# A routing table from one 256-column product per token: gate parts side by side, steps of four tokens, row one-hots on ScalarE

**Trace summary.** The page is one execution under the profiler, slowest core; times in us unless marked ns, Lnnn a source line. Parts: engine busy times, 40 slices in busy tenths (PEclk is TensorE's granted clock), DMA queues, the critical chain, the costliest instruction groups (busy, mean ns, idle before and its releaser), DMA issues. The chain is left out here.

```text
span 2893.5 us, 40246 instructions
## 1 busy us (share of the span) xinstructions
PE 2825.4 (98%) x14268; PEld 2419.7 (84%) x14268; DVE 1800.2 (62%) x3751; ACT 1055.7 (36%) x1512; POOL 851.6 (29%) x551
## 2 busy tenths in 40 slices
PE   8999999999999999999999999999999999999998
PEld 6776878888788888889999998888877787788887
DVE  6587565678687774038889987544335686454433
ACT  4324432333344444233333434323232336332222
POOL 0121202445433333458888881000020230000000
PEclk9999999999999999999999999999999999999999
DMA  4222433444445455479999995333335100232332
GB/s 153 82 88 77 138 110 106 142 133 145 138 153 196 169 180 201 148 238 358 393 381 394 392 394 215 95 102 93 97 103 133 45 30 1 81 103 95 101 96 80
DMA packets 185930, 461.27 MB, mean 159 GB/s; under 512 B 26818, under 2 KB 82626, under 8 KB 184643
## 3 DMA queue, kind: packets, MB, share of 16 engines
q1 hardware_dynamic: 158786, 358.73, 37.5%
q0 software_dynamic: 25344, 75.59, 6.7%
q10 hardware_dynamic: 1664, 25.19, 2.1%
HBM read 394.40 MB, written 65.01 MB: 159 GB/s over the span
## 5 line engine op out<-in xcount | busy, mean ns | idle before, releaser
L746 POOL TENSOR_TENSOR s_lo<-ex_raw,s_hi 128x1024 fp32r<-128x1024 f32 x96 | 242.5, 2528 | 346.8 <-ACT s_hi L732 346.8
L87 PE MATMUL cb_y<-cb_g_hi,s_hi 128*128 128x368 f32 x1024 | 337.8, 330 | 5.4 <-DVE cb_g_lo L2492 3.4
L88 PE MATMUL cb_y<-cb_g_lo,s_hi 128*128 128x368 f32 x1024 | 337.4, 330 | 0.0
L89 PE MATMUL cb_y<-cb_g_hi,s_lo 128*128 128x368 f32 x1024 | 337.4, 329 | 0.0
L87 PE MATMUL bs_ps<-x_hi,s_hi 128*128 128x512 f32 x576 | 229.0, 398 | 2.3 <-PEq L2055 2.3
L89 PE MATMUL bs_ps<-x_hi,s_lo 128*128 128x512 f32 x576 | 224.5, 390 | 0.0
L88 PE MATMUL bs_ps<-x_lo,s_hi 128*128 128x512 f32 x576 | 224.3, 389 | 0.0
L2536 POOL DMA_INDIRECT cb_rows<-in_peer_v,ex_chosen x144 | 193.1, 1341 | 70.0 <-issue 42.1
L2499 DVE SCALAR_TENSOR_TENSOR cb_totals<-cb_rows,cb_weight,cb_totals 128x1024 f32<-128x1024 f32 x142 | 181.8, 1280 | 47.2 <-DMA cb_rows<-in_peer_v,ex_chosen 45.4
L2531 POOL DMA_INDIRECT cb_units_of<-hidden,ex_chosen x144 | 192.0, 1333 | 44.8 <-issue 43.7
L87 PEld LDWEIGHTS cb_y<-cb_g_hi,s_hi 128*128 128x128 f32 x1024 | 192.9, 188 | 6.3 <-DVE s_lo L2489 3.9
(11 more groups left out here) (595 smaller groups left out, 6952.1 us busy)
## 6 DMA issues: line engine op xcount, KB each, us to landing
ex_raw<-in_peer_u SPq DMA_DIRECT2D x96, 512.0 KB, 3.6
ex_raw<-in_peer_v SPq DMA_DIRECT2D x96, 512.0 KB, 9.8
ffn_raw<-in_gu SPq DMA_DIRECT2D x82, 512.0 KB, 3.5
hidden<-up_out SPq DMA_DIRECT2D x128, 256.0 KB, 2.2
routing<-br_out ACTq DMA_DIRECT2D x8, 3072.0 KB, 9.1
cb_route<-routing SPq DMA_DIRECT2D x32, 768.0 KB, 11.3
cb_unit<-hidden SPq DMA_DIRECT2D x128, 192.0 KB, 9.8
ffn_raw<-in_down SPq DMA_DIRECT2D x42, 512.0 KB, 3.5
```

Of the source, the lines that this page charges most:

```text
L87: pe.matmul(out, w_high, x_high, start=first, stop=False, skip_group_check=skip)
L88: pe.matmul(out, w_high, x_low, start=False, stop=False, skip_group_check=skip)
L89: return pe.matmul(out, w_low, x_high, start=False, stop=last, skip_group_check=skip)
L746: eng.tensor_tensor(self.lo[:, s, :], self.raw[s], self.hi[:, s, :].bitcast(F32), ALU.subtract).then_inc(self.split, 1)
```

**Timings so far.**

- median of 3 runs: 2896.81 us (2896.3 to 2900.96)
- the profiled execution: 2895.25 us, its span 2893.5 us
- granted TensorE clock: 0.995 of full speed
- TensorE products: 2825.4 us busy, 98% of the span
- VectorE: 1800.2 us, 62%
- ScalarE: 1055.7 us, 36%
- GpSimd: 851.6 us, 29%
- products of the 72 panels: from 788.5 us to 1268.5 us of the span

**Task.**

```python
def blk(args):
    xb, eb, gb = args              # 128 tokens, their 128 experts, their gates
    ub = u_tab[eb]
    vb = v_tab[eb]
    a = jax.nn.gelu(jnp.einsum('td,ted->te', xb, ub))
    return jnp.einsum('te,ted->td', (gb * a), vb)
```

**Patch.** Only `build_routing` changes. The gates are cut into a high part (rounded to fp32r) and the low rest. VectorE makes the column one-hots for four tokens at a time, and multiplies them by the two gate parts, which stand side by side: 256 columns for a token. ScalarE makes the row one-hots as Relu(1 - |row - i|), with an Abs for each token and one Relu for the four. TensorE does one fp32r product of 256 columns per token, and VectorE adds the two halves and transposes in one reduction. Three buffers hold steps where two did. 96 steps of four tokens stand behind the first 64 of the 72 panels, one behind each even panel (counted from 0) and two behind each odd one, and the loop is written out. Row one-hots and gate parts lie in buffers of the stage that follows.

```diff
--- before.py
+++ after.py
@@ -2238,60 +2238,72 @@
 def build_routing(nc, stream, done, iota, packed, routing, load_ahead, ahead):
-    B = 8
+    B, DEEP = 4, 3
     BLOCK = TOKENS
-    steps = BLOCK // B
+    per_block = BLOCK // B
     n_blocks = DENSE // BLOCK
-    FROM = done // RING
-    TAIL = stream.n - done - n_blocks * steps
-    PER = 2 if 2 * steps % RING == 0 else 4
+    n_steps = n_blocks * per_block
+    panels = stream.n - done
+    def steps_behind(p):
+        return range(min(n_steps, 3 * p // 2), min(n_steps, 3 * (p + 1) // 2))
+    def tokens_of(n):
+        return slice(SPARSE + n * B, SPARSE + (n + 1) * B)
     with ExitStack() as ctx:
         c = Chip(nc, ctx)
-        slot = c.sb("br_slot", [P, 2, 3, B])
-        row_hot = c.sb("br_row", [P, 2, B, N_KEYS])
-        col_hot = c.sb("br_col", [P, 2, B, N_KEYS])
+        rows_hot = ahead.route[:, 1].rearrange("p b s -> p (b s)").rearrange("p (k b n) -> p k b n", k=DEEP, b=B)
+        gate_high, gate_low = ahead.prod[:, 0, :], ahead.prod[:, 1, :]
+        cols_hot = c.sb("br_col", [P, DEEP, B, 2, N_KEYS], F32R)
         block_out = c.sb("br_out", [P, 2, N_KEYS, BLOCK])
-        banks = [c.ps(f"br_bank{i}", [P, 4, N_KEYS]) for i in range(4)]
+        banks = [c.ps(f"br_bank{i}", [P, B, 2, N_KEYS]) for i in range(DEEP)]
         stream.take_banks(c, "bs")
-        S = {x: c.sem(f"br_{x}") for x in ("picked", "hots", "product", "taken", "stored0", "stored1")}
+        S = {x: c.sem(f"br_{x}") for x in ("parts", "distance", "rows", "equal", "cols", "product", "taken",
+                                           "stored0", "stored1")}
         stored = [S["stored0"], S["stored1"]]
+        hot_shape = [P, B, N_KEYS]
         with nc.Block() as block:
-            def both(eng, body, unit=None):
-                with eng.Fori(0, n_blocks // PER) as it:
-                    for o in range(PER):
-                        for step in range(steps):
-                            at = o * steps + step
-                            if unit is not None:
-                                unit(it * (PER * steps // RING) + FROM, at, False)
-                            body(it, o, step, it * (PER * steps) + at, at % 2)
-                if unit is not None:
-                    for k in range(TAIL):
-                        unit(n_blocks * steps // RING + FROM, k, True)
             @block.vector
             def _(dve):
-                dve.sem_inc(S["picked"], 2)
-                dve.sem_inc(S["hots"], 2)
-                def body(it, o, step, n, k):
-                    at = bass.ds(n * B + SPARSE, B)
-                    dve.wait_ge(S["hots"], n + 1)
-                    dve.tensor_copy(slot[:, k], packed[:, :, at]).then_inc(S["picked"], 1)
-                    dve.wait_ge(S["picked"], n + 1 + 2)
+                gates = packed[:, 2, SPARSE:]
+                dve.tensor_copy(gate_high.bitcast(F32R), gates).then_inc(S["parts"], 1)
+                dve.wait_ge(S["parts"], 1)
+                dve.tensor_tensor(gate_low, gates, gate_high, ALU.subtract).then_inc(S["parts"], 1)
+                dve.wait_ge(S["parts"], 2)
+                def cols(n):
+                    k = n % DEEP
+                    if n >= DEEP:
+                        dve.wait_ge(S["product"], n - DEEP + 1)
+                    at = slice(n * B, (n + 1) * B)
+                    high, low = cols_hot[:, k, :, 0, :], cols_hot[:, k, :, 1, :]
+                    dve.tensor_tensor(low, iota[:].unsqueeze(1).broadcast_to(hot_shape),
+                                      packed[:, 1, tokens_of(n)].unsqueeze(2).broadcast_to(hot_shape), ALU.is_equal
+                                      ).then_inc(S["equal"], 1)
+                    dve.wait_ge(S["equal"], 2 * n + 1)
+                    dve.tensor_tensor(high, low.bitcast(F32), gate_high[:, at].unsqueeze(2).broadcast_to(hot_shape),
+                                      ALU.mult).then_inc(S["equal"], 1)
+                    dve.wait_ge(S["equal"], 2 * n + 2)
+                    dve.tensor_tensor(low, low.bitcast(F32), gate_low[:, at].unsqueeze(2).broadcast_to(hot_shape),
+                                      ALU.mult).then_inc(S["cols"], 1)
+                def take(n):
+                    o, step = n // per_block % 2, n % per_block
                     dve.wait_ge(S["product"], n + 1)
-                    for b in range(B):
-                        dve.tensor_scalar(row_hot[:, k, b, :], iota[:], slot[:, k, 0, b:b + 1],
-                                          slot[:, k, 2, b:b + 1], ALU.is_equal, ALU.mult)
-                        last = dve.tensor_scalar(col_hot[:, k, b, :], iota[:], slot[:, k, 1, b:b + 1], None,
-                                                 ALU.is_equal)
-                    last.then_inc(S["hots"], 1)
-                both(dve, body)
+                    if n >= 2 * per_block:
+                        dve.wait_ge(stored[o], 16 * (n // per_block // 2))
+                    bank = banks[n % DEEP]
+                    dve.tensor_reduce(block_out[:, o, :, step * B:(step + 1) * B].rearrange("p n b -> p b n"),
+                                      bank[:].rearrange("p b h n -> p b n h"), AX.X, ALU.add).then_inc(S["taken"], 1)
+                cols(0)
+                cols(1)
+                for n in range(n_steps):
+                    if n + 2 < n_steps:
+                        cols(n + 2)
+                    take(n)
                 ahead.vector(dve, stream)
             @block.gpsimd
@@ -2301,51 +2313,65 @@
             @block.tensor
             def _(pe):
-                pe.sem_inc(S["product"], 2)
-                def body(it, o, step, n, k):
-                    pe.wait_ge(S["hots"], n + 1 + 2)
-                    pe.wait_ge(S["taken"], n + 1)
+                def step(n):
+                    k = n % DEEP
+                    pe.wait_ge(S["rows"], n + 1)
+                    pe.wait_ge(S["cols"], n + 1)
+                    if n >= DEEP:
+                        pe.wait_ge(S["taken"], n - DEEP + 1)
                     for b in range(B):
-                        last = pe.matmul(banks[2 * k + b // 4][:, b % 4, :], row_hot[:, k, b, :],
-                                         col_hot[:, k, b, :], start=True, stop=True)
+                        last = pe.matmul(banks[k][:, b].rearrange("p h n -> p (h n)"),
+                                         rows_hot[:, k, b, :].bitcast(F32R),
+                                         cols_hot[:, k, b].rearrange("p h n -> p (h n)"), start=True, stop=True)
                     last.then_inc(S["product"], 1)
-                both(pe, body, lambda g, k, ends: stream.tensor(pe, g, k))
+                for p in range(panels):
+                    stream.tensor(pe, 0, done + p)
+                    for n in steps_behind(p):
+                        step(n)
             @block.scalar
             def _(act):
-                act.sem_inc(S["taken"], 2)
+                def rows(n):
+                    k = n % DEEP
+                    if n >= DEEP:
+                        act.wait_ge(S["product"], n - DEEP + 1)
+                    hot = rows_hot[:, k].bitcast(F32R)
+                    for b in range(B):
+                        token = SPARSE + n * B + b
+                        last = act.activation(hot[:, b, :], iota[:], ACT.Abs, bias=packed[:, 0, token:token + 1],
+                                              scale=-1.0)
+                    last.then_inc(S["distance"], 1)
+                    act.wait_ge(S["distance"], n + 1)
+                    act.activation(hot, rows_hot[:, k], ACT.Relu, bias=1.0, scale=-1.0).then_inc(S["rows"], 1)
+                def store(o):
+                    act.wait_ge(S["taken"], (o + 1) * per_block)
+                    act.dma_start(routing[o].rearrange("i j s -> i (j s)"),
+                                  block_out[:, o % 2].rearrange("p j s -> p (j s)")).then_inc(stored[o % 2], 16)
+                rows(0)
+                to_store = 0
+                for p in range(panels):
+                    if p == panels - 1:
+                        ahead.scalar(act, stream)
+                    stream.scalar(act, 0, done + p, ends=True)
+                    for n in steps_behind(p):
+                        if n + 1 < n_steps:
+                            rows(n + 1)
+                    while to_store < n_blocks and 3 * p // 2 >= (to_store + 1) * per_block + 1:
+                        store(to_store)
+                        to_store += 1
                 for o in range(2):
-                    act.sem_inc(stored[o], 16)
-                def body(it, o, step, n, k):
-                    act.wait_ge(S["product"], n + 1 + 2)
-                    act.wait_ge(stored[o % 2], it * (PER // 2 * 16) + 16 * (o // 2 + 1))
-                    for i in range(2):
-                        at = step * B + 4 * i
-                        last = act.copy(block_out[:, o % 2, :, at:at + 4].rearrange("p n b -> p b n"),
```

(19 more changed lines are left out.)

**Forecast.** TensorE was taken to bound the panels: 44 us saved on products and 72 us lost waiting turn 479 us into 507 us, 28 us more, so 2925 us was predicted, between 2902 and 2948.

**After the run.** Run time went up by 2.3%.

The changed kernel takes 2965.16 us (median; 2961.79 to 2970.73), the kernel before 2898.89 us in the same comparison (2896.3 to 2903.75). The ratio is 1.0226, with a 95% interval of 1.0209 to 1.0243: slower by 66.3 us. The profiled execution took 2964.74 us, its span is 2963.0 us, and the mean granted clock 0.982.

The account below looks back on a forecast made before the run.

Parts of the forecast that it names:

- the late one-hots: Behind each odd panel, the second step's row one-hots come after the Gelu, ready at 2.7 us with handoffs.
- the price of the wait: At the second step behind odd panels, TensorE stands 2.25 us, 32 times: 72 us.
- the saving: In TensorE's token products, 256 columns take half of 512, 0.113 us, which takes 44 us off the path.
- The forecast of 14.5 us for a pair of panels with three steps: In the panels, a pair costs 10.86 + 1.36 + 2.25 = 14.5 us on TensorE.
- VectorE sets nothing here: In a pair of panels, VectorE takes 10 us, inside the period unless GpSimd's split stretches its passes.

**Why the prediction was wrong: the wait was forecast, its effect on the clock was not.**

The change made the kernel slower by 66 us (2965.2 against 2898.9 us) because ScalarE makes the row one-hots only one step ahead. Behind every odd panel TensorE does two steps, and the one-hots of the second come after that panel's Gelu. TensorE sits idle 2.04 us for them, 32 times, 65.3 us in all; and the waiting lets its clock fall, to a mean of 0.94 of full speed over the last 72 panels. Those panels took 542.4 us where they had taken 480.0. With the row one-hots made two steps ahead, and nothing else altered, the waits were gone, the clock was back at 1.00, and the kernel took 2859.8 us, 38 us less than before the change.

- **Right: the late one-hots.** The prediction read from the program's order that the second step's one-hots come after the Gelu, and put the second step 2.7 us behind the first, 72 us in all. The trace shows 2.67 us. With the one-hots late, but the waits filled with products whose result is overwritten, the 72 panels took 513.4 us; with the one-hots two steps ahead they took 440.3 us. The difference, 73.1 us, is the price of the wait at full clock. It is more than the 65.3 us of idle time, as the second step would have started 0.47 us after the first: 2.20 us lost, 32 times, is 70.4 us. One reading in the working is off and changes nothing: the 0.20 us to the start of the Gelu count from the start of the first step (1005.29 us in the kernel before), as the sum uses them, and not from the issue of the panel's last product, which that trace has at 1005.06 us.
- **Nearly right: the saving.** Halving a 512-column product gave 0.113 us for a token, and 44 us saved. Four tokens take 0.47 us from the start of one step to the next instruction, 0.118 us each, and the 72 panels went from 480.0 to 440.3 us once nothing waited, 39.7 us. The 0.005 us more for each of 384 tokens are 1.9 us of what is missing; the rest was not looked into.
- **Wrong: the price of the wait was taken at the clock of the kernel before.** Its panels ran at a granted clock of 1.00, with TensorE busy for 479.6 of 480.0 us. The forecast of 14.5 us for a pair of panels with three steps is a sum without a term for a slower clock. A pair that kept its clock took 14.71 us; the next, which lost it, took 16.29 us, at 0.90, with panel products 0.43 us apart instead of 0.226, and without any longer wait. That happened in 17 of 31 pairs, at 1.6 us each, and once more behind the last wait. With products put into the waits, and the one-hots as late as before, the clock stayed at 1.00 and the 72 panels took 513.4 us instead of 542.4. So 29.0 us, as much as the whole slowdown that was forecast, was the clock. The kernel with filled waits took 2937.0 us, inside the predicted range of 2902 to 2948 us; the changed kernel, with its slower clock, took 2965.2. The Trainium skill's page "TensorE: Matmul & The Clock Gate", in the section "Part 1: The HAM clock gate (the "warmup" mystery)", says that the engine's recent activity sets a clock gate with two levels, half and full; the 0.43 and 0.226 us agree, and so does the clock of 1.00 when the waits are filled.
- **Right, by a thin margin: VectorE sets nothing here.** The prediction put VectorE at 10 us for a pair of panels, inside the period unless GpSimd stretched its passes. GpSimd's subtraction does hold them up: one of 0.69 us took 2.77 us, beginning 0.24 us after a subtraction of 2.46 us had (the rows below). The reduction, taken at 1.3 us, took 1.22. The page "SBUF — State Buffer" of the Trainium skill, in its section "SBUF: two separate sides", says that a VectorE operation with two SBUF inputs and a GpSimd operation that reads SBUF exclude each other; the row agrees. But in the kernel with the row one-hots two steps ahead, where a pair of panels takes 12.40 us and VectorE is busy for 12.19 of them in one, TensorE waited for it not once.

Against the forecast of 28 us (44 saved, 72 lost), the panels measured 39.7 saved, 73.1 lost and 29.0 lost to the clock: 62.4 us. The 5.7 us of difference after the panels (1630.7 against 1625.0 us) lie within the 7 us by which runs of the kernel before differ, and were not looked into.

The timeline of the delayed pass, in the changed kernel:

```profile
1009.03 2.46 POOL L746 TENSOR_TENSOR s_lo<-ex_raw,s_hi 128x1024 fp32r<-128x1024 f32 x1 [5.25 <-ACT s_hi L732]
...
1009.27 2.77 DVE L2286 TENSOR_TENSOR br_col<-br_col,cb_prod 128x512 fp32r<-128x512 f32 x1
...
1012.07 0.69 DVE L2289 TENSOR_TENSOR br_col<-br_col,cb_prod 128x512 fp32r<-128x512 f32 x1
```

**What to carry to other kernels.**

Where steps are spread unevenly over a loop, count for the fullest turn how far ahead each producer runs: one step ahead is too few where a turn holds two, and the spare buffer helps only if the producer is issued early enough to use it. When a change makes the busiest engine wait, price the wait twice: the time that the wait itself takes, and the slower clock that may follow it (here 73.1 and 29.0 us). To see which of the two costs what, put products that change nothing into the wait: here the 72 panels then took 513.4 instead of 542.4 us. Look at the next engine too before expecting more from such a kernel: with the waits gone, VectorE was busy for 12.19 of the 12.40 us of a pair of panels.

**What was not expected of the hardware.**

Waits of 2.04 us, one in each pair of panels (14.7 to 16.3 us) and with TensorE busy in between, brought the mean clock of 542 us down to 0.94. Not every wait did: with the same wait, 14 of 31 pairs kept 1.00 and 17 had 0.90. What decides which was not tried.
